# Expert stage of a decoder block: another order of the expert pairs' steps on TensorE

## The edit

A turn of the loop now does, on TensorE: the transposed scatter weights of pair i-2, the transposes of the activations of pair i-1, the bias of pair i, scatter of pair i-2, gate_up of pair i, down of pair i-1, and gather of pair i+1. Accumulator banks, the order of VectorE's and ScalarE's steps, and the order in which the weights are loaded follow from that: a turn's down chunks are those of the pair before. The first pair's down weights are no longer loaded in 1 MiB pieces; its 16 gate_up pieces lie in twelve ring places and four other buffers. The extra steps come at the end of turns 5, 8 and 11, after the gather. In the diff the function `pair_turn` stands three times: first for TensorE, then for ScalarE, then for VectorE.

```diff
--- before.py
+++ after.py
-EMBED_PAIR, REST_PAIR = PAIRS // 4, PAIRS // 2
...
-FINE_UP, FINE = 2 * KD, 3 * KD
-BIG_UP, PER_PAIR = KD, KD + KD // 2
+FINE = 2 * KD
+BIG_UP, PER_TURN = KD, KD + KD // 2
 RING = (0, 1, 2, 4, 5, 3)
 BIGS = len(RING)
 FINE_RING = (0, 1, 2, 3, 4, 5, 8, 9, 10, 11, 6, 7)
-EXTRAS = 6
-ALL_USED = FINE + (PAIRS - 1) * PER_PAIR
+EXTRAS = FINE - SLOTS
+ALL_USED = FINE + (PAIRS - 1) * PER_TURN + KD // 2
+EMBED_TURN, ROUTE_TURN, BIAS_TURN = 5, 8, 11
 PLE_BLOCK = MIXER_BLOCKS
+PLE_RAW = (10, 11, 6, 7)
...
-        SUM_BANKS = (6, 7, 4, 5)
+        SUM_BANKS = (4, 5, 6, 7)
...
-        extra_places = (B[2][:, :], B[1][:, :], hT[:, :, :].rearrange("p k s -> p (k s)"), B[5][:, :], B[7][:, :], B[6][:, :])
+        extra_places = (B[2][:, :], B[7][:, :], B[6][:, :], B[1][:, :])
...
+        def down_chunk(s, pair, h, c):
+            return (0 if is_last_down(s, pair) else BIG_UP) + 2 * (c // 4) + h
...
-            load_fine(15)
-            sp.wait_ge(logitT_psum, 1)
-            load_fine(14)
-            for q in range(3):
+            for q in range(BIGS):
                 sp.wait_ge(used, 2 * q + 2)
-                load_big(first, q, 2 + q % 2)
-            for f in range(SLOTS + EXTRAS, FINE):
-                sp.wait_ge(used, f - SLOTS - EXTRAS + 7)
-                load_fine(f)
-            for q in range(3, BIGS):
-                sp.wait_ge(used, SLOTS + EXTRAS + 2 * (q - 3) + 2)
-                load_big(first, q, 2 + q % 2)
-            for q in range(BIGS, PER_PAIR):
+                load_turn(q, 1)
+            for q in range(BIGS, PER_TURN):
                 sp.wait_ge(used, FINE + q - BIGS + 1)
-                load_big(first, q, 2 + q % 2)
-            with sp.Fori(2, PAIRS) as pair:
-                for q in range(PER_PAIR):
-                    sp.wait_ge(used, PER_PAIR * pair + q + FINE - PER_PAIR - BIGS + 1)
-                    load_big(first, q, 2 * pair + q % 2)
+                load_turn(q, 1)
+            with sp.Fori(2, PAIRS) as turn:
+                for q in range(PER_TURN):
+                    sp.wait_ge(used, PER_TURN * turn + q + FINE - PER_TURN - BIGS + 1)
+                    load_turn(q, turn)
+            for q in range(KD // 2):
+                sp.wait_ge(used, PER_TURN * (PAIRS - 1) + q + FINE - BIGS + 1)
+                load_down(first, q, q // 2, N_EXPERTS - 2 + q % 2)
...
             def act_to_width(s, pair):
-                        last = pe.transpose(ps[:, half, j * P:(j + 1) * P], gate[:, half * N + j:(half + 1) * N:4], ident)
+                        last = pe.transpose(ps[:, 6 + half, j * P:(j + 1) * P], gate[:, half * N + j:(half + 1) * N:4], ident)
...
             def scatter_weights(s, pair):
                 pe.wait_ge(s.sw_ready, pair + 1)
-                pe.wait_ge(s.up_read, pair + 1)
                 for i in range(TILES):
-                    last = pe.transpose(ps[:, 2, i * P:(i + 1) * P], weighted[:, i, :], ident)
+                    last = pe.transpose(ps[:, 3, i * P:(i + 1) * P], weighted[:, i, :], ident)
                 last.then_inc(s.swt_done, 1)
-            def scatter(s, pair):
+            def scatter(s, pair, actT_read=None):
                 pe.wait_ge(s.st_ready, pair + 1)
                 pe.wait_ge(s.os_ready, pair + 1)
                 for i in range(4):
                     n, tile = i // 2, i % 2
+                    if actT_read is not None and n:
+                        pe.wait_ge(s.actT_ready, actT_read + i - 2)
                     mm(ps[:, SUM_BANKS[i], :], scatterT[:, tile * P:(tile + 1) * P],
                        slot_rows[:, n * N:(n + 1) * N], True, True).then_inc(s.scattered, 1)
...
-            def pair_steps(pair, is_first=False, is_last=False, has_rest=False, has_embedding=False):
+                pe.wait_ge(bias_read, 4)
+            def pair_turn(turn, is_first=False, is_last=False):
                 if not is_first:
-                    pe.wait_ge(first.st_ready, pair)
-                    up_bias(first, pair)
-                gate_up(first, pair)
+                    pe.wait_ge(first.up_read, turn)
+                    scatter_weights(first, turn - 2)
+                pe.wait_ge(first.hg_ready, 2 * turn + 2)
+                act_to_width(first, turn - 1)
+                pe.wait_ge(first.up_read, turn)
+                up_bias(first, turn, range(0, 3))
                 if not is_first:
-                    scatter(first, pair - 1)
-                    scatter_weights(first, pair)
-                    act_to_width(first, pair)
-                    if not is_last:
-                        pe.wait_ge(first.acc_done, 4 * pair - 2)
-                        gather(first, pair + 1)
+                    pe.wait_ge(first.st_ready, turn - 1)
+                up_bias(first, turn, range(3, 4))
+                if not is_first:
+                    scatter(first, turn - 2, 2 * turn - 1)
+                gate_up(first, turn)
+                if is_first:
+                    pe.wait_ge(first.actT_ready, 2 * turn)
                 else:
-                    gather(first, 1)
-                    scatter_weights(first, 0)
-                    act_to_width(first, 0)
-                if is_last:
-                    pe.wait_ge(first.acc_done, 4 * pair - 2)
-                elif not is_first:
-                    pe.wait_ge(first.acc_done, 4 * pair)
-                down(first, pair, 6 if is_last else 4)
-                if has_embedding:
-                    project_ple()
-                    pe.wait_ge(ple_read, 4)
-                if has_rest:
-                    route_rest()
-                    output_bias()
-                    pe.wait_ge(bias_read, 4)
+                    pe.wait_ge(first.acc_done, 4 * turn - 4)
+                down(first, turn - 1)
+                if not is_last:
+                    gather(first, turn + 1)
             pe.wait_ge(xn_ready, TILES)
             gather(first, 0)
-            pair_steps(0, is_first=True)
-            with pe.Fori(1, EMBED_PAIR) as pair:
-                pair_steps(pair)
-            pair_steps(EMBED_PAIR, has_embedding=True)
-            with pe.Fori(EMBED_PAIR + 1, REST_PAIR) as pair:
-                pair_steps(pair)
-            pair_steps(REST_PAIR, has_rest=True)
-            with pe.Fori(REST_PAIR + 1, PAIRS - 1) as pair:
-                pair_steps(pair)
-            pair_steps(PAIRS - 1, is_last=True)
+            gate_up(first, 0)
+            gather(first, 1)
+            pair_turn(1, is_first=True)
+            with pe.Fori(2, EMBED_TURN) as turn:
+                pair_turn(turn)
+            pair_turn(EMBED_TURN)
+            project_ple(EMBED_TURN)
+            with pe.Fori(EMBED_TURN + 1, ROUTE_TURN) as turn:
+                pair_turn(turn)
+            pair_turn(ROUTE_TURN)
+            route_rest(ROUTE_TURN)
+            with pe.Fori(ROUTE_TURN + 1, BIAS_TURN) as turn:
+                pair_turn(turn)
+            pair_turn(BIAS_TURN)
+            output_bias(BIAS_TURN)
+            with pe.Fori(BIAS_TURN + 1, PAIRS - 1) as turn:
+                pair_turn(turn)
+            pair_turn(PAIRS - 1, is_last=True)
+            pe.wait_ge(first.up_read, PAIRS)
+            scatter_weights(first, PAIRS - 2)
+            act_to_width(first, PAIRS - 1)
+            scatter(first, PAIRS - 2, 2 * PAIRS - 1)
+            scatter_weights(first, PAIRS - 1)
+            down(first, PAIRS - 1, 0)
             pe.wait_ge(first.acc_done, 4 * (PAIRS - 1))
             scatter(first, PAIRS - 1)
...
+            def pair_turn(turn):
+                read_actT(first, turn - 1)
+                sigmoid(first, turn)
+                read_down(first, turn - 1)
...
-            def pair_steps(pair, is_first=False, is_last=False, has_rest=False, has_embedding=False):
+            def pair_turn(turn, is_first=False, is_last=False):
+                if not is_first:
+                    read_weights(first, turn - 2)
+                    accumulate(first, turn - 2)
                 if not is_last:
-                    make_onehot(first, (2 * pair + 2, 2 * pair + 3))
-                make_weighted(first, (2 * pair, 2 * pair + 1))
-                clamp(first, pair)
+                    make_onehot(first, (2 * turn + 2, 2 * turn + 3))
+                make_weighted(first, (2 * turn - 2, 2 * turn - 1))
+                clamp(first, turn)
                 if not is_last:
-                    select_bias(first, (2 * pair + 2, 2 * pair + 3))
-                activate(first, pair)
-                if not is_first:
-                    accumulate(first, pair - 1)
-                read_weights(first, pair)
+                    select_bias(first, (2 * turn + 2, 2 * turn + 3))
+                activate(first, turn)
                 if not is_last:
-                    read_gather(first, pair + 1)
-                if has_embedding:
-                    for i in range(4):
-                        dve.wait_ge(ple_psum, i + 1)
-                        n, tile = i // 2, i % 2
```

(130 more changed lines are left out.)

114 lines of the change are left out of this document (51 added, 63 removed).

## The computation

```python
top_val, top_idx = lax.top_k(xt @ w_router + b_router, 4)
top_w = jax.nn.softmax(top_val, axis=-1)
# for each expert e, on the tokens routed to it:
act = swiglu_clamped(xblk @ w_gate_up[e] + b_gate_up[e])   # w_gate_up[e]: 1024 x 2048
yb  = act @ w_down[e] + b_down[e]                           # w_down[e]:    1024 x 1024
# weighted by top_w and added back to the tokens' rows
```

## Where the time went without the edit

| | us |
|---|---|
| time, median of 3 runs | 1279.79 (1279.17 to 1281.67) |
| the profiled execution, its time | 1282.06 |
| its span in the trace | 1280.2 |
| TensorE matmul busy | 1167.5 (91% of the span) |
| VectorE busy | 391.9 (31%) |
| ScalarE busy | 203.7 (16%) |
| TensorE idle before a matmul of L562, for gate_up weights | 48.9 |

### One profiled run, no edit

The page is one execution under the profiler, slowest core; times in us unless marked ns, Lnnn a source line. Parts: engine busy times, 40 slices in busy tenths (PEclk is TensorE's granted clock), DMA queues, the critical chain, the costliest instruction groups (busy, mean ns, idle before and its releaser), DMA issues.

```text
span 1280.2 us, 13360 instructions
## 1 busy us (share of the span) xinstructions
PE 1167.5 (91%) x5340; PEld 604.9 (47%) x5341; DVE 391.9 (31%) x620; ACT 203.7 (16%) x267; POOL 8.9 (1%) x19
## 2 busy tenths in 40 slices
PE   7999999989988989889989897999898988989887
PEld 6888888854343424243434343333334343434236
DVE  6955656532030303031312112221203030303045
ACT  5364444320000101010100000000000000001034
POOL 0000000000000000000000000000000000000001
PEclk9999999989999999899999999899999999999998
DMA  9854455769899999998999999989999999999960
GB/s 348 298 180 157 133 197 195 306 275 382 365 401 428 424 428 413 430 388 345 424 428 402 427 398 429 394 373 424 428 405 427 427 411 426 397 431 391 429 276 34
DMA packets 56658, 456.88 MB, mean 357 GB/s; under 512 B 5406, under 2 KB 6860, under 8 KB 30316
## 3 DMA queue, kind: packets, MB, share of 16 engines
q1 hardware_dynamic: 54316, 451.98, 85.9%
q10 hardware_dynamic: 2304, 4.37, 1.0%
HBM read 455.28 MB, written 1.05 MB: 356 GB/s over the span
## 4 chain that ended last, share of the span: by engine, by line
PE 70%; DMA 18%; DVE 10%; issue 1%; SPq 0%; ACT 0%; DVEq 0%; POOLq 0%; POOL 0%
PE ps L562 69%; DMA ring<-in_w_gate_up 17%; DVE B L1484 2%; DVE x L1495 2%; DVE B L1480 2%; DVE B L1475 2%; DVE B L1476 2%; PE ps L569 1%; SPq L480 0%; DVE sel L1343 0%; DMA x<-in_x 0%; DVE over_xn L1262 0%; ACT over_hT L1018 0%; ACT B L1136 0%; PE ps L828 0%
## 5 line engine op out<-in xcount | busy, mean ns | idle before, releaser
L562 PE MATMUL ps<-ring,B 128*64 128x512 f32 x3024 | 677.1, 605 | 50.4 <-DMA ring<-in_w_gate_up 48.9
L562 PEld LDWEIGHTS ps<-ring,B 128*64 128x64 f32 x3024 | 226.4, 140 | 481.5 <-issue 477.9
L1475 DVE TENSOR_SCALAR B<-ps 128x1024 f32<-128x1024 f32 x16 | 19.6, 1224 | 645.4 <-PE ps L562 645.4
L562 PE MATMUL ps<-w_split,over_hT 128*128 128x512 f32 x544 | 174.5, 398 | 3.3 <-DVE w_split L1253 2.7
L1253 DVE TENSOR_TENSOR w_split<-ring,w_split 128x1024 fp32r<-128x1024 f32 x88 | 105.9, 1222 | 69.6 <-ACT w_split L1010 67.6
L562 PEld LDWEIGHTS ps<-w_split,over_hT 128*128 128x128 f32 x544 | 103.7, 192 | 25.3 <-issue 3.1
L562 PE MATMUL ps<-w_split,over_xn 128*128 128x512 f32 x288 | 113.7, 395 | 0.0
L1010 ACT CAST w_split<-ring 128x1024 fp32r<-128x1024 f32 x88 | 91.2, 1054 | 105.0 <-PE ps L562 105.0
L1127 ACT ACTIVATE B<-B 128x1024 f32<-128x1024 f32 x16 | 16.9, 1057 | 560.8 <-DVE B L1475 560.8
L562 PE MATMUL ps<-B 128*128 128x512 f32 (+3 forms) x288 | 93.5, 499 | 3.4 <-DVE B L1444 1.5
L562 PE MATMUL ps<-B,xn 128*128 128x128 f32 x512 | 76.1, 318 | 13.6 <-DVE x L1495 13.0
(11 more groups left out here) (147 smaller groups left out, 389.5 us busy)
## 6 DMA issues: line engine op xcount, KB each, us to landing
ring<-in_w_gate_up SPq DMA_DIRECT2D x120, 2048.0 KB, 13.3
ring<-in_w_down SPq DMA_DIRECT2D x60, 2048.0 KB, 17.1
ring<-in_w_in SPq DMA_DIRECT2D x28, 1024.0 KB, 5.2
ring<-in_w_gate_up SPq DMA_DIRECT2D x12, 1024.0 KB, 9.5
ring<-in_w_branch SPq DMA_DIRECT2D x8, 1024.0 KB, 7.0
ring<-in_w_down SPq DMA_DIRECT2D x6, 1024.0 KB, 13.1
ring<-in_w_out SPq DMA_DIRECT2D x4, 1024.0 KB, 4.9
ring<-in_w_ple_gate SPq DMA_DIRECT2D x4, 1024.0 KB, 16.4
```

The costliest lines, as they stand in the source:

```text
L562: return pe.matmul(out, lhsT, rhs, start=start, stop=stop, skip_group_check=True)
L1475: step(ve.tensor_scalar(gate, two_banks(0), LIMIT, None, ALU.min), s.gate_ready)
```

## Measured

Change in run time: +0.65%.

| | before | after |
|---|---|---|
| time, median of 6 runs each, run side by side (us) | 1280.73 (1278.45 to 1284.95) | 1289.95 (1287.0 to 1292.11) |
| ratio, with its 95% interval | | 1.0065 (1.0044 to 1.0087) |
| span of the profiled execution (us) | 1280.2 | 1288.9 |
| TensorE matmul busy (us) | 1167.5 | 1167.2 |
| TensorE idle ahead of the gate_up and down matmuls; of it ended by the weights named most often (us) | 50.4; 48.9 | 73.6; 67.1 |

What follows compares the result with a forecast made beforehand. The weight stream and the one long gap in which TensorE uses no weights were taken to alternate as the limit. Plain turns 3, extra steps 2 and start 3 us made 8 us on 1279.8: 1288 us, range 1267 to 1299.

Steps and rivals of the forecast that it cites:

- Plain turns: Expert-stage turns: the gap without weight use moves between down and gate_up, not shrinking; 0.2 us more a turn, 3 in all.
- The way to a faster kernel that the prediction named: New gap's TensorE steps back to back, 12.3 us; 1 us less a turn over 14, start no worse: 1267 us; faster 0.29.
- The start: Pipeline start: 16 pieces rather than 18 in place, ring full during the first gather; 3 us more.
- The extra steps: Turns 5, 8 and 11: they lengthen the long gap, where before a weight wait took up part; 2 us more.
- The end: After the turns: the last down, scatter and sums take as long as before.

## Looking back

### Why the prediction was right, and which of its terms were not

The prediction was 1288 us, slower, and 1289.95 us came out. The way in which it got there is what the runs showed at the start and at the extra steps: the stretch in which TensorE frees no weight buffer (the gap) is moved and not shortened, and is lengthened at these places. For the plain turns it forecast a loss that did not come, and the sizes of its other terms were off too. That they came to 8 us all the same is luck.

The main cause of the loss is that the new order makes this gap longer at four places, the start of the pipeline and turns 5, 8 and 11, so that the weight stream stands still behind a full ring, while a plain turn gains little or nothing. With the first gap alone cut from 11.0 to 6.7 us the new kernel went from 1291.01 to 1282.95 us, that is from 0.86% to 0.25% over the kernel before. With the three extra steps (the embedding's projection, the rest of the routing, the output bias) alone moved out of the gap, to between gate_up and down, it took 1275.61 us, 0.28% less than the kernel before. The first change takes back 7.8 us and the second 12 to 14 us, of a loss of 8 to 11 us. Together this is more than the loss, as the extra steps cost time in the old order too (9.7 us, by leaving them out), and part is given back at the end: the stretch behind the last paired turn takes 60.5 us instead of 63.6 us.

- Plain turns, "0.2 us more a turn, 3 us in all": this did not come. The new gap was put together step by step to 13.3 us and set against 13.15 us for the old one. At full clock the two are alike: 11.5 to 11.6 us after the change in nearly all plain turns (13.3 in one), 11.3 to 11.6 us before it, and 13.1 to 13.2 us there where the gather ran in part at the lower clock. The prediction had read such a turn. The kernel before by stretches, the same gather in two neighbouring turns:

```profile
736.90:742.30 5.40, 5.40 (x32) 5.32 (x32) 1.75 (x3) 0.00 (x0) 0.00 (x0) 0.68 1.00 428
...
797.30:801.20 3.90, 3.90 (x32) 3.83 (x32) 1.77 (x3) 0.00 (x0) 0.00 (x0) 1.00 1.00 424
```

  At the granted clock of 1.00 the gather takes 4.04 us, in either kernel, and not 5.5; in the same sum the transposes stand with 1.3 us where the trace has 1.47 (1.30 is the wait ahead of them). Both gaps held the slow gather, so it made their sizes wrong rather than their difference; a difference of 0.15 us was too small to build 3 us on. By the prediction's own figures, some 20 us without a free buffer against the 29.4 us of stream that six hold, such a gap alone would not stop the stream; in the turn that it read the stream did stop, for an estimated 2 us (412 GB/s from 729 to 790 us). But the length of a plain gap does not set every turn: over one turn of the new kernel with an 11.5 us gap the stream moved 426 GB/s, without a standstill. Without the extra steps a turn takes 59.9 us in the new order and 60.0 us in the old one. Both are near the 58.8 us that the weights of a pair need at 428 GB/s, so about 1 us a turn was all that either could still gain. The way to a faster kernel that the prediction named, a new gap of 12.3 us with its steps back to back, failed here: the gap came out even shorter, but the old one was as short, and the start was worse. (Its 1 us over 14 turns makes 1265.8 and not 1267 us.)
- The start, "3 us more": the traces show 10.4 us by the time pair 2's gate_up is done; in further traces of this start it is 8 to 14 us. The two reasons named, two pieces of 1 MiB fewer loaded ahead and a ring that stands full during the first gather, are those that the traces show, but 3 us is too little for both. The two pieces alone are 4.9 us of stream at 428 GB/s, and the stream stood still an estimated 5.1 us longer than before. The prediction left out that nothing yet hides pair 0's activation: TensorE waits 3.32 us for VectorE ahead of the transposes, and then runs at 0.53 of its clock, so that the gap took 11.0 us against 6.6 us before the change. With pair 0's down loaded ahead and done in its old place the kernel took no less (1291.34 us): the two pieces were back, but the unhidden activation then stood one turn later, that gap took 16.6 us, and the stream stood still 3.4 us longer again.
- The extra steps, "2 us more": 5.4 us, uncertain by some 5. Left out of both kernels, they were worth 15.1 us in the new order and 9.7 us in the old one. The reason given was right, that they now stand where no wait for weights takes them up. What the term does not hold is the wait within a step: the turn with the rest of the routing took 5.9 us more than a plain one though its matmuls take under 1 us, as TensorE waits 2.66 us for VectorE's chain and then runs at about half its clock through bias and scatter.
- The end, "as long as before": 3.1 us less by the traces. From the end of the last paired turn to the last down is 5.1 us in the new order (1228.39 to 1233.48) and 6.9 us in the old one (1216.57 to 1223.45), where clamp and activation come first: 1.8 us. Another 2.0 us come from the stage behind the last scatter, 33.5 instead of 35.5 us, where TensorE's first 8 us were granted 0.75 and then 0.50 of the clock before the change, and 0.57 and then 0.91 after it; in between 0.7 us are lost. That the clock differs there by the order of the steps is not shown.

So 3 + 2 + 3 us were forecast. The two profiles show 10.4 us lost at the start, 1.4 us in the 13 turns behind it, extra steps included, and 3.1 us given back at the end, 8.7 us in all. Within the 13 turns the extra steps cost 11.4 us more than before, and the plain turns, 59.7 against 60.5 us, took nearly all of that back; without the extra steps the plain turns are level. The runs without extra steps put 5.4 us on these steps and 2.9 us on all the rest. How the loss is shared between start and extra steps therefore stays open to within some 5 us: traces of one and the same start differ by 6 us by the time pair 2's gate_up and pair 1's down are done (428.9 to 435.1 us).

### What to carry to other kernels

In a stage that streams weights through a ring, look for the stretches in which the consumer frees nothing, and place small extra work where the consumer waits for the stream anyway: here the same three steps cost 15 us behind the gather, and moving them to between gate_up and down took 12 to 14 us off the kernel. First see whether the stream stands still there at all: a gap that the ring takes up, as the 11.5 us of a plain turn here, gains little by being shortened. Software pipelining hides a chain only once the pipeline is full; here the first turn paid for it, and 7.8 us came back when that chain was taken out of the first turn's order. Before a duration goes into a sum, look at the granted clock of its stretch.

### What the runs showed of the hardware

A wait for VectorE of 2.66 us, and one of 3.32 us, cost TensorE more than their own length: in the stretches behind them it was granted 0.53 of its clock for 6 to 11 us, and the scatter took 6.49 us there instead of 3.70, while behind waits of 1.36 and 1.58 us it kept 1.00. The length of the wait does not decide it, though: behind one of 1.44 us bias and scatter were granted 0.73, and behind one of 3.64 us for weights the next 7 us ran at 1.00. The Trainium skill says of the two levels, in "TensorE: Matmul & The Clock Gate", section "What's actually happening", that the throttled level is the default and activity releases it. The trace agrees in part, with 0.53 behind two idle stretches and 1.00 in the plain gap where the steps follow each other, and 1.00 also behind the idle 3.64 us.

The weight stream kept 427 to 431 GB/s over whole slices of 32 us, with loads from HBM of 2 MiB one behind the other. The Trainium skill's page "DMA: Bandwidth & Descriptors", section "Bandwidth", lists 425 GB/s for a single load of 16 MB and 341 for one of 1 MB, on one core whose neighbour is idle; the trace agrees with the larger one.
